# Sharing two PSUM banks as one list of uses across the end of a neighbourhood attention and the start of a memory attention

## The diff under test

Banks 5 and 6 are now described by one list of 34 uses, SLOTS: Fourier pairs 0 to 29, memory query 0, pair 30, memory query 1, pair 31. A query in this list is projected in two halves in the bank, copied by VectorE, squared by GpSimd, and its sum of squares goes into the same bank. The norms of queries 0 and 1 are taken by ScalarE at steps 62 and 66 of its attention loop. Queries 2 and 3 are projected into banks 0 and 1 in steps 64 and 65, and the first memory scores use banks 2 and 7. GpSimd's first three squares stand ahead of its loads of w_f and the gate weights. The folds are put at the beginning and at the end of iterations 16 to 19, and the first two column blocks ahead of the last memory outputs. The scaled queries (mqb) have a new place in SBUF. In the diff below the moved body of the memory loop is shown as the diff has it.

```diff
+SLOTS = [("f", i) for i in range(30)] + [("q", 0), ("f", 30), ("q", 1), ("f", 31)]
...
         omT = reg(W0 + 8192, 8192).rearrange("p (k t) -> p k t", k=4)
-        mqb = [reg(W0 + 24576 + 512 * i, 512) for i in range(2)]
+        mqb = [reg(W0 + 18944 + 512 * i, 512) for i in range(2)]
...
-        FOLD_AT = {16: (0,), 17: (1, 2), 18: (3, 4), 19: (5, 6, 7)}
+        FOLD_FIRST, FOLD_AT = {17: (1,), 18: (3,), 19: (6, 7)}, {16: (0,), 17: (2,), 18: (4, 5)}
...
         def query_bank(i):
-            return ps[6 if i == 1 else 5]
+            return ps[i - 2 if i in (2, 3) else 5]
+        def score_bank(m, c):
+            return ps[(2, 7)[c] if m == 0 else c]
...
         def gpsimd_prog(e):
+            def square(i):
+                if i == 0:
+                    e.wait_ge(v_pm, 48)
+                e.wait_ge(m_cp, i + 1)
+                if i >= 2:
+                    e.wait_ge(m_s, i - 1)
+                e.tensor_tensor(out=msq[i % 2], in0=mtq[i % 3], in1=mtq[i % 3], op=ALU.mult).then_inc(m_sq, 1)
...
             e.dma_start(out=wmq, in_=wmq_d).then_inc(d_wmq, 16)
+            for i in range(3):
+                square(i)
...
                 e.dma_start(out=wg[dc], in_=wg_d[dc]).then_inc(d_wg[dc], 16)
-            for i in range(16):
-                e.wait_ge(m_cp, i + 1)
-                if i >= 2:
-                    e.wait_ge(m_s, i - 1)
-                e.tensor_tensor(out=msq[i % 2], in0=mtq[i % 3], in1=mtq[i % 3], op=ALU.mult).then_inc(m_sq, 1)
+            for i in range(3, 16):
+                square(i)
...
-            def fourier_in(i, half):
-                if half == 0 and i >= 2:
-                    e.wait_ge(a_x, i - 1)
+            def slot_in(t, half):
+                kind, i = SLOTS[t]
+                out = ps[5 + t % 2][:]
+                if half == 0 and t >= 2:
+                    was, n = SLOTS[t - 2]
+                    if was == "f":
+                        e.wait_ge(a_x, n + 1)
+                    else:
+                        e.wait_ge(m_ln, n + 1)
+                if kind == "q" and half == 0:
+                    e.wait_ge(d_wmq, 16)
                 for k in range(4 * half, 4 * half + 4):
-                    ins = e.matmul(ps[5 + i % 2][:], lhsT=HT[:, k, i:4096:32], rhs=wu[:, k, :], start=(k == 0), stop=(k == 7))
+                    if kind == "f":
+                        ins = e.matmul(out, lhsT=HT[:, k, i:4096:32], rhs=wu[:, k, :], start=(k == 0), stop=(k == 7))
+                    else:
+                        ins = e.matmul(out, lhsT=wmq[:, k, 0:128], rhs=h_rows(k, 8 * i, 8), start=(k == 0), stop=(k == 7))
                 if half == 1:
-                    ins.then_inc(p_u, 1)
-            def row_transform(i):
-                e.wait_ge(v_u, i + 1)
-                e.matmul(ps[5 + i % 2][:], lhsT=row_dft, rhs=Ur[i % 2], start=True, stop=True).then_inc(p_x, 1)
+                    ins.then_inc(p_u if kind == "f" else p_mq, 1)
+            def slot_out(t):
+                kind, i = SLOTS[t]
+                out = ps[5 + t % 2][:]
+                if kind == "f":
+                    e.wait_ge(v_u, i + 1)
+                    e.matmul(out, lhsT=row_dft, rhs=Ur[i % 2], start=True, stop=True).then_inc(p_x, 1)
+                else:
+                    e.wait_ge(m_sq, i + 1)
+                    e.matmul(out, lhsT=ones, rhs=msq[i % 2], start=True, stop=True).then_inc(m_s, 1)
...
                 h, tb = i // 4, i % 4
-                if i < 2:
-                    e.wait_ge(a_x, 31 + i)
-                    e.wait_ge(d_wmq, 16)
+                if i in (2, 3):
+                    e.wait_ge(a_e, 179 + i)
+                elif i == 4:
+                    e.wait_ge(m_ln, 2)
...
                     outputs(s - 2)
-                if s < 62:
-                    fourier_in((s + 2) // 2, s % 2)
-                if s in (62, 64):
-                    query_projection((s - 62) // 2)
+                if s < 66:
+                    slot_in((s + 2) // 2, s % 2)
+                if s in (64, 65):
+                    query_projection(s - 62)
...
                     turn_outputs(s - 3)
-                if s % 2 == 0 and s // 2 < 32:
-                    row_transform(s // 2)
-            e.wait_ge(a_e, SB[64])
-            e.wait_ge(a_ot, 64)
-            e.wait_ge(a_x, 32)
-            for i in range(20):
-                if 2 <= i < 16:
-                    query_projection(i)
-                for q in FOLD_AT.get(i, ()):
-                    fold_wf(q)
-                if 1 <= i < 17:
-                    u = i - 1
-                    if u == 0:
-                        e.wait_ge(m_cp, 2)
-                    else:
-                        e.wait_ge(m_ln, u)
-                    e.wait_ge(m_sq, u + 1)
-                    e.matmul(ps[6][:], lhsT=ones, rhs=msq[u % 2], start=True, stop=True).then_inc(m_s, 1)
-                if i >= 4:
-                    m, h = i - 4, (i - 4) // 4
-                    if m >= 2:
-                        e.wait_ge(v_mo, m - 1)
-                        e.wait_ge(a_ml, m - 1)
-                    for c in range(2):
-                        e.wait_ge(a_me, 2 * m + c + 1)
-                        ins = e.matmul(ps[3 + m % 2][:], lhsT=vm[:, c, h * 128:(h + 1) * 128], rhs=pt[(2 * m + c) % 4], start=(c == 0), stop=(c == 1))
-                    ins.then_inc(p_mo, 1)
-                    for c in range(2):
-                        ins = e.matmul(ps[(2, 7)[m % 2]][:], lhsT=ones, rhs=pt[(2 * m + c) % 4], start=(c == 0), stop=(c == 1))
-                    ins.then_inc(p_md, 1)
-                if 2 <= i < 18:
-                    m, h = i - 2, (i - 2) // 4
-                    e.wait_ge(v_mq, m + 1)
-                    if m >= 1:
-                        e.wait_ge(a_me, 2 * m)
-                    for c in range(2):
-                        e.matmul(ps[c][:], lhsT=kmT[:, h, c * 128:(c + 1) * 128], rhs=mqb[m % 2], start=True, stop=True).then_inc(p_ms, 1)
-            e.wait_ge(d_tab, 16)
-            e.wait_ge(d_xt, 32)
-            for q in range(20):
+                if s % 2 == 0 and s // 2 < 34 and SLOTS[s // 2][0] == "f":
+                    slot_out(s // 2)
+                if s % 2 == 1 and s // 2 < 34 and SLOTS[s // 2][0] == "q":
+                    slot_out(s // 2)
+            def column_dft(q):
...
                 if q == 0:
+                    e.wait_ge(d_tab, 16)
+                    e.wait_ge(d_xt, 32)
...
+            e.wait_ge(a_e, SB[64])
+            for i in range(2, 20):
+                if 4 <= i < 16:
+                    query_projection(i)
+                for q in FOLD_FIRST.get(i, ()):
+                    fold_wf(q)
+                if 3 <= i < 17:
+                    u = i - 1
+                    if u == 2:
+                        e.wait_ge(a_x, 32)
+                    else:
+                        e.wait_ge(m_ln, u)
+                    e.wait_ge(m_sq, u + 1)
+                    e.matmul(ps[6][:], lhsT=ones, rhs=msq[u % 2], start=True, stop=True).then_inc(m_s, 1)
+                if i == 19:
+                    column_dft(0)
+                    column_dft(1)
+                if i >= 4:
+                    m, h = i - 4, (i - 4) // 4
+                    if m >= 2:
+                        e.wait_ge(v_mo, m - 1)
+                        e.wait_ge(a_ml, m - 1)
+                    else:
+                        e.wait_ge(a_ot, 64)
+                    for c in range(2):
+                        e.wait_ge(a_me, 2 * m + c + 1)
+                        ins = e.matmul(ps[3 + m % 2][:], lhsT=vm[:, c, h * 128:(h + 1) * 128], rhs=pt[(2 * m + c) % 4], start=(c == 0), stop=(c == 1))
+                    ins.then_inc(p_mo, 1)
+                    for c in range(2):
+                        ins = e.matmul(ps[(2, 7)[m % 2]][:], lhsT=ones, rhs=pt[(2 * m + c) % 4], start=(c == 0), stop=(c == 1))
+                    ins.then_inc(p_md, 1)
+                if 2 <= i < 18:
+                    m, h = i - 2, (i - 2) // 4
+                    e.wait_ge(v_mq, m + 1)
+                    if m == 1:
+                        e.wait_ge(m_cp, 4)
+                    elif m >= 2:
+                        e.wait_ge(a_me, 2 * m)
+                    for c in range(2):
+                        e.matmul(score_bank(m, c)[:], lhsT=kmT[:, h, c * 128:(c + 1) * 128], rhs=mqb[m % 2], start=True, stop=True).then_inc(p_ms, 1)
+                for q in FOLD_AT.get(i, ()):
+                    fold_wf(q)
+            for q in range(2, 20):
+                column_dft(q)
...
+            def query_rstd(u):
+                t1 = mtf[u % 2]
+                if u >= 2:
+                    e.wait_ge(v_mq, u - 1)
+                e.wait_ge(m_s, u + 1)
+                e.activation(out=t1, in_=ps[5 if u < 2 else 6][:], func=AF.Ln, scale=1.0 / 128, bias=EPS).then_inc(m_ln, 1)
+                e.wait_ge(m_ln, u + 1)
+                e.activation(out=t1, in_=t1, func=AF.Exp, scale=-0.5).then_inc(m_ex, 1)
...
```

(79 more changed lines are left out.)

## The program it belongs to

```python
h = rmsnorm(x, norm1_g)
z = h @ w_in      # na_q, na_k, na_v | f_u | m_q | gates
qa = rmsnorm(na_q.reshape(B, S, 8, 64), na_q_g)
ka = rmsnorm(na_k.reshape(B, S, 8, 64), na_k_g)
va = na_v.reshape(B, S, 8, 64)
y_na = neighbourhood_attention_2d(qa, ka, va, na_rpb) @ w_na_o
y_f = fourier_mix(f_u) @ w_f          # real part of a 2-D DFT over positions and the channels of a group
qm = rmsnorm(m_q.reshape(B, S, 4, 128), mem_q_g)
km = rmsnorm(mem_kv[..., :512].reshape(B, M, 4, 128), mem_k_g)
vm = mem_kv[..., 512:].reshape(B, M, 4, 128)
y_mem = memory_cross_attention(qm, km, vm) @ w_mem_o      # softmax over 256 memory tokens
merged = gates[:, :, 0] * y_na + gates[:, :, 1] * y_f + gates[:, :, 2] * y_mem
x = x + merged @ w_out
x = x + jnp.square(jax.nn.relu(rmsnorm(x, norm2_g) @ w_ff1)) @ w_ff2
```

## The kernel as it stood

| what | value |
|---|---|
| time, median of 3 runs | 1146.79 us (1145.9 to 1147.89) |
| the profiled execution's own time | 1145.79 us |
| its span | 1144.3 us on the slowest of 8 cores (1140.6 to 1144.3) |
| PE busy | 1082.0 us, 95% |
| DVE busy | 580.2 us, 51% |
| ACT busy | 544.2 us, 48% |
| POOL busy | 39.6 us, 3% |
| chain that ended last, by engine | PE 82%, ACT 6%, issue 5%, DVE 4%, DMA 3% |
| memory projections (L542) | first starts at 301.4 us, last ends near 358.8 us |
| column DFT (L643) | 378.42 us to 387.73 us |

### Its profile

How to read it: one execution, slowest core, us unless ns; L and a number is a source line. 1 busy time by engine, 2 the same in 40 slices (tenths; PEclk the granted TensorE clock), 3 DMA queues, 4 the chain that set the end, 5 groups by cost and what they waited for, 6 DMA issues and landing times.

```text
span 1144.3 us, 18479 instructions; the slowest of 8 cores (1140.6 to 1144.3 us)
## 1 busy us (share of the span) xinstructions
PE 1082.0 (95%) x5745; PEld 530.3 (46%) x5854; DVE 580.2 (51%) x1005; ACT 544.2 (48%) x980; POOL 39.6 (3%) x56
## 2 busy tenths in 40 slices
PE   3898988989798999999999999999999999999998
PEld 1354456666443544444444444444444444444443
DVE  3567957776555644444444465435251616070707
ACT  3788778888688422222222245342425151606060
POOL 0000000000122000000000000000000000000000
PEclk9999999999998999999999999999999999999999
DMA  9935521341290571112220640040404040404007
GB/s 290 231 137 194 177 73 34 60 96 33 61 226 10 127 132 31 21 24 37 38 38 0 197 98 1 1 74 1 74 1 74 1 74 1 75 0 74 1 1 294
DMA packets 28140, 89.01 MB, mean 78 GB/s; under 512 B 2576, under 2 KB 14992, under 8 KB 21648
## 3 DMA queue, kind: packets, MB, share of 16 engines
q0 software_dynamic: 7072, 36.96, 18.3%
q1 hardware_dynamic: 20976, 50.86, 13.8%
HBM read 110.10 MB, written 12.58 MB: 107 GB/s over the span
## 4 chain that ended last, share of the span: by engine, by line
PE 82%; ACT 6%; issue 5%; DVE 4%; DMA 3%; ACTq 0%; SPq 0%; POOL 0%; DVEq 0%; POOLq 0%
PE ps L725 19%; PE ps L737 19%; PE ps L661 14%; PE ps L675 5%; PE ps L702 5%; PE ps L494 4%; DMA arena<-w_qkv 3%; PE ps L512 2%; PE ps L672 2%; PE ps L474 2%; PE ps L525 2%; DVE arena L944 1%; PE ps L467 1%; PE ps L542 1%; ACT arena L846 1%
## 5 line engine op out<-in xcount | busy, mean ns | idle before, releaser
L1138 DVE TENSOR_TENSOR arena<-ps,arena 128x512 f32<-128x512 f32 x256 | 176.9, 692 | 255.7 <-PE ps L737 220.6
L725 PE MATMUL ps<-arena 128*128 128x512 bf16 x1004 | 221.6, 379 | 1.1
L737 PE MATMUL ps<-arena 128*128 128x512 bf16 x1003 | 221.2, 379 | 1.1
L917 ACT ACTIVATE arena<-ps 128x512 f32<-128x512 f32 x128 | 76.3, 596 | 242.5 <-PE ps L725 241.8
L661 PE MATMUL ps<-arena 128*128 128x512 bf16 x752 | 179.9, 379 | 0.8
L725 PEld LDWEIGHTS ps<-arena 128*128 128x128 bf16 x1024 | 100.4, 98 | 120.7
L737 PEld LDWEIGHTS ps<-arena 128*128 128x128 bf16 x1024 | 100.0, 98 | 121.0
L883 ACT ACTIVATE arena<-ps,vec 128x512 f32<-128x512 f32 x96 | 66.0, 687 | 179.5 <-PE ps L661 179.5
L1103 DVE TENSOR_TENSOR arena<-arena,ps 128x512 f32<-128x512 f32 x96 | 66.0, 688 | 130.8 <-PE ps L675 94.0
L661 PEld LDWEIGHTS ps<-arena 128*128 128x128 bf16 x768 | 75.1, 98 | 90.4
L828 ACT ACTIVATE arena<-ps 128x512 bf16<-128x512 f32 (+1 forms) x184 | 86.1, 554 | 7.3 <-PE ps L512 6.9
(11 more groups left out here) (110 smaller groups left out, 960.2 us busy)
## 6 DMA issues: line engine op xcount, KB each, us to landing
arena<-xT SPq DMA_DIRECT2D x23, 1024.0 KB, 7.3
arena<-w_ff POOLq DMA_DIRECT2D x16, 1024.0 KB, 12.7
arena<-w_gate POOLq DMA_DIRECT2D x8, 1024.0 KB, 9.8
y<-arena SPq DMA_DIRECT2D x15, 512.0 KB, 2.7
arena<-w_qkv SPq DMA_DIRECT2D x6, 1024.0 KB, 14.4
xscratch<-arena SPq DMA_DIRECT2D x64, 64.0 KB, 2.0
arena<-xscratch SPq DMA_DIRECT2D x2, 2048.0 KB, 21.7
arena<-nabias POOLq DMA_DIRECT2D x4, 832.0 KB, 7.9
```

Source lines behind the costliest of these rows:

```text
L725: ins = e.matmul(ff_bank(g)[:], lhsT=w1s[s][:, k, fc * 128:(fc + 1) * 128], rhs=h2T[:, k, tb * 512:(tb + 1) * 512], start=(k == 0), stop=( ...
L737: ins = e.matmul(ff_bank(g)[:], lhsT=w2s[s][:, fc, d * 128:(d + 1) * 128], rhs=aTs[s][:, fc, tb * 512:(tb + 1) * 512], start=(fc == 0), st ...
L917: e.activation(out=t, in_=ff_bank(48 * grp + i)[:], func=AF.Relu).then_inc(a_rl, 1)
L1138: e.tensor_tensor(out=x1[tb][:, d, :], in0=ff_bank(g)[:], in1=x1[tb][:, d, :], op=ALU.add).then_inc(v_f2, 1)
```

## Expected

TensorE was taken to bound the kernel except at the two ends of the memory attention, with ScalarE setting the pace between. Gains of 4.3, 4.0 and 0.2 us sum to 8.5 us, giving 1138.3 us, range 1135.0 to 1142.5.

## On the chip

New time over old: 0.9952, so close to no change.

The changed kernel takes 1139.51 us (median of 5 runs, 1138.69 to 1142.86), the kernel before 1146.79 us. The ratio is 0.9952 with a 95% interval of 0.9937 to 0.9967, so 5.5 us less (3.8 to 7.2); the two medians are 7.3 us apart. In some executions of either kernel the cores of one die run at a lower clock and the time is some per cent longer; they are left out of every comparison here. The profiled execution took 1142.86 us; its slowest core spans 1141.3 us, and six of the eight cores 1135.9 to 1137.2 us. The two slow ones, cores 4 and 5, had a granted clock of 0.72 in the window from 57 to 63 us, long before the changed code, where the other six had 1.00.

The account below looks back on a forecast made before the run.

Parts of the forecast that it names:

- the front: Last attention steps up to the first memory exponentials: these come at 314.4 instead of 318.66, a gain of 4.3 us.
- the middle: Memory attention between its two ends: ScalarE, busy 24.62 of 26 us, sets the pace and keeps the 4.3 us gained before.
- the end: From exponentials at 361.79 to the column transform: spread folds and full clock give about 12.6 us instead of 16.6, 4.0 less.
- The two new waits: Last attention steps: second query's first half waits for Ln (about 1.5 us), third query's sum for the last Fourier copy (1.6).
- Two column blocks ahead of the last outputs: Back of the memory attention: perhaps 0.2 us gained, since VectorE's copies bind soon after.
- The Fourier load: Transposed load ahead of the column transform: starts some 8 us later but has over 15 us of slack.
- The rival, a slower kernel: Longer new waits each drop TensorE's clock (some 2.5 us), Fourier load late; about 1150 us; chance 0.03 of slower by over 0.2%.

## Review

### Why the prediction was right in the main and too high in its size

The main cause of the gain is that TensorE's wait of 2.54 us ahead of the first memory query's sum of squares is gone, and with it the fall of the clock behind it, and that the first memory queries are ready when ScalarE's stage begins. The stage meant here runs on each core from its first attention output matmul to its first gate matmul; it took 218.2 us before and 212.9 us after in the median of the cores, 5.3 us less (time ratio 0.9952, 0.9937 to 0.9967). With the list of uses alone, folds as before, the stage got 3.75 us shorter. Spreading the folds and moving two column blocks, alone, brought 1.55 us.

**The time.** 1138.3 us was forecast, 1139.51 us measured. The saving was forecast as 8.5 us; the ratio gives 5.5 us, the two medians are 7.3 us apart, and the stage of a median core lost 5.3 us. The forecast was reckoned on the profiled core of the kernel before, and for that core it comes close: its stage took 220.9 us, 8.0 us more than the 212.9 us after. That closeness is in part luck. Taken on that core, the front brought 3.0 us where 4.3 was forecast, the middle 1.2 us where nothing was forecast, and the end 3.9 us where 4.2 was: the first two errors cancel.

**The front: waits replaced, clock kept.** The forecast replaced two waits (1.58 and 2.54 us) by two shorter ones and reckoned with full clock behind them. Right as a mechanism. Before, all eight cores had a lowered clock behind the wait of 2.54 us (0.50, or 1.2 GHz, from 313 to 316 us on core 0); after, none. The two new waits were forecast as 1.5 and 1.6 us and are 1.57 and 1.61 us. How much the clock alone is worth was shown with eight unread matmuls put into the old wait: the third projection fell from 3.34 to 1.89 us, and the first memory exponentials came 1.7 us sooner, so 1.7 of the 2.85 us of the front. With GpSimd's first squares put ahead of its weight loads, and nothing else, the first exponentials came as early as after the whole change on the three cores that kept their clock; what the list of uses adds at the front is thus mainly that all cores keep it. The Trainium skill, "TensorE: Matmul & The Clock Gate", section "What's actually happening", says that 1.2 GHz is the default state and that activity releases it to 2.4 GHz; by that rule filling the wait should keep the clock, and the traces agree: in the window from 311 to 317 us of core 0 the granted clock is 0.72 before, and 1.00 with the idle matmuls as after the change.

**The front: its size.** The forecast of 4.3 us was 1.45 us too high; the measured value is 2.85 us. The term that was mis-sized is the schedule of the last attention steps, in which the forecast has no wait but the two new ones. The outputs of steps 62 and 63 wait 0.71 and 0.52 us more for ScalarE's copy out of their bank. The first copy stands behind ScalarE's exponentials, the second waits for a transpose that stands behind a projection on TensorE. The next transpose stands behind the next projection too, so ScalarE stands idle for 3.38 us until 314.60 on core 0, and then has five instructions to run before the first memory exponentials at 316.67, though their scores started at 314.82. This is read from the timeline; no run moved the projections to test it.

**The middle keeps what the front brings.** Right, and it even added 1.15 us. From the fifth to the 14th pair ScalarE takes 30.5 us before and after (331.31 to 361.79, and 328.06 to 358.56). But the first four pairs took 12.65 us before (318.66 to 331.31 on the profiled core) and 11.39 us after (316.67 to 328.06 on core 0). That term was missing in the sum. The likely reason, which no run isolates, is that queries 2 and 3 are projected already; the list of uses alone shows the same 11.4 us, and full clock alone does not bring it, since with the idle matmuls these pairs took 13.0 us.

**The end: the folds.** The mechanism was right, the term mis-sized for most cores: 4.0 us forecast, 1.35 us measured in the median. I read 16.6 us from the profiled core, from the 14th pair to the column transform. That core and one other had a lowered clock there; six of eight had not, and core 0 took 14.3 us (360.58 to 374.88). After the change it takes 12.94 us from there to the column blocks behind the last outputs (358.56 to 371.50), close to the 12.6 us reckoned. The profile shows the slowest core, and this one was slowest because of the very drop that I then counted as the rule. For the cores that had it the saving was indeed larger: the whole stage took 219.7 and 220.9 us before, 212.8 to 213.4 us on all cores after. And since the time is that of the slowest core, such a core often sets it. In 32 of the 39 runs of the kernel before that stand beside the experiments the slowest core had a mean granted clock of 0.991 or less, as the profiled core has; in the five runs after, no core had less than 0.994. Where in the span those cores lost their clock is recorded for the profiled run alone.

**Two column blocks ahead of the last outputs.** Wrong in sign: a gain of 0.2 us was forecast, and with the blocks put back behind the outputs the stage was 0.9 us shorter (22.05 to 21.15 us at the end). The forecast said that VectorE's copies bind soon after, which is true, but missed that they start only when the last memory product is done, and the blocks delay that product by 0.9 us: VectorE waits 2.44 us for it with the blocks ahead and 1.54 us without.

**The Fourier load.** Forecast 8 us later with over 15 us of slack. Its issue moved by 22.5 us (308.00 to 330.49 on core 0): it waits for the last stores, which were now issued at 316.85, behind the weight loads, and took 13.0 us to land. Its own transfers took at most 27.3 us, so they landed by 358.5 us, some 11 us ahead of the first column block (369.75). The column transform thus didn't wait for it: its first block starts right behind the last fold.

**The rival, a slower kernel.** It had the new waits longer than reckoned and the clock lowered behind each, at some 2.5 us each. The waits are there, but they are 1.6 us at most and none of them lowered the clock on any core. Its price was too high as well: filling the old wait, which kept the clock, brought 1.7 us.

**What stays open.** With the front wait filled by idle matmuls, or shortened by putting GpSimd's squares ahead of its weight loads, the clock fell at the folds on eight and on seven cores instead of two, and of the 1.7 us hardly any was left in the stage (218.35 and 217.85 us against 218.2 before; time ratios 0.9988 and 0.9994). Some 1.4 us went at the folds and 0.3 to 0.45 between the first and the fifth pair. With idle matmuls and spread folds together no core had the drop, and the stage was 215.55 us. That the second drop takes most of the gain back is shown; why it became more frequent, although TensorE was busy nearly all the time between the two places, is not.

### What to carry to other kernels

A wait of TensorE costs its own length and then what the lowered clock adds, so look at the granted clock behind each wait, and fill waits at all idle places of a stage together: a gain at one end was lost again at the other until both were filled. Before reading a term from the profiled core, compare the same stretch on the other cores; the slowest core is often the one with an extra drop. Reckon both values: the typical core tells what the change does to a stage, and the slowest one sets the time. When work is moved ahead of another piece to fill a wait, follow the piece that it delays to the engine that binds behind it: here two column blocks held back VectorE by 0.9 us.

### What the runs showed of the hardware

- With GpSimd's squares ahead, the same wait of 1.56 or 1.57 us ahead of the same matmul left the clock at 1.00 on three cores and lowered it on five. The length of the wait alone doesn't decide, and the same kernel differs from core to core.
- A lowered clock cost here 1.45 us on eight matmuls of 512 columns (3.34 against 1.89 us), and 1.4 us on the stretch at the folds (24.85 against 23.4 us).
- Transfers of 64 KB that landed 2.0 us after issue in the median took up to 13.0 us when issued at 316.85, behind three loads of 1 MB issued from 312.77 to 314.65: the load that waits for them was issued at 330.49, 13.6 us later. That the loads held them back is likely, but no run moved them.
